# Moving two token turns of a router stage ahead of its positions products

## The diff under test

On TensorE all six token turns are issued ahead of the positions products, followed by one unread product into bank 6. Behind the positions products one unread product into bank 4 is left, where there were two. On VectorE the evictions of turns 4 and 5 are issued ahead of the slots computation instead of behind the first pick.

```diff
-            def idle(n):
-
-                for _ in range(n):
-                    give(mm(ps[4][:, :], ident, const[:, 0:512], start=True, stop=True))
+            def idle(bank):
+
+                give(mm(ps[bank][:, :], ident, const[:, 0:512], start=True, stop=True))
 
             def slots(l):
 
                 lr_turn(l)
-                for n in range(4):
+                for n in range(6):
                     tokens(l, n)
+                idle(6)
                 pe.wait_ge(sem("sel_ready"), l + 1)
                 at = ps[6]
...
                 last.then_inc(sem("pos_ps"), 1)
-                for n in range(4, 6):
-                    tokens(l, n)
-                idle(2)
+                idle(4)
...
             def slots(l):
 
+                for n in range(4, 6):
+                    tokens(l, n)
                 v.wait_ge(sem("sel_ready"), l + 1)
                 v.wait_ge(sem("pos_ps"), l + 1)
                 step(stt(slot[:, :, 0:NE], ps[6][:, 0:TT * NE].rearrange("p (t n) -> p t n", t=TT), NOWHERE, sel, ADD, MUL))
                 step(cp(slot[half_rows(1), 2, 0:NE], slot[half_rows(0), 2, 0:NE]))
                 picks(l, 0)
-                for n in range(4, 6):
-                    tokens(l, n)
```

## The program it belongs to

```python
g_val, g_idx = lax.top_k(g_prob, 1)
e_logits = jnp.take_along_axis(e_logits, g_idx[:, :, None], axis=1)[:, 0]
e_val, e_idx = lax.top_k(e_prob, EXPERT_TOPK)
weights = g_val * e_val / jnp.sum(e_val, axis=-1, keepdims=True)
expert = g_idx * EXPERTS_PER_GROUP + e_idx
combine = jnp.sum(jax.nn.one_hot(expert, N_EXPERTS, dtype=F32) * weights[..., None], axis=1)
...
act = jax.nn.silu(h1) * h3 * combine[:, :, None].astype(t.dtype)
y = jnp.einsum('tef,efd->td', act, w2)
```

## Where the time went without the edit

| what | value |
|---|---|
| median of 3 runs | 964.99 us (962.6 to 969.34) |
| profiled execution, its own time | 961.97 us |
| profiled execution, its span | 960.1 us |
| mean granted TensorE clock | 0.983 of full speed |
| busy: TensorE, VectorE, ScalarE | 906.2, 318.8, 173.2 us |
| DMA | 316.22 MB, mean 329 GB/s |

### Profiler output for the unedited kernel

How to read it: one execution, slowest core, us unless ns; L and a number is a source line. 1 busy time by engine, 2 the same in 40 slices (tenths; PEclk the granted TensorE clock), 3 DMA queues, 4 the chain that set the end, 5 groups by cost and what they waited for, 6 DMA issues and landing times.

```text
span 960.1 us, 13145 instructions
## 1 busy us (share of the span) xinstructions
PE 906.2 (94%) x5368; PEld 498.3 (52%) x5368; DVE 318.8 (33%) x797; ACT 173.2 (18%) x385; POOL 40.0 (4%) x68
## 2 busy tenths in 40 slices
PE   6999999998789899999999989999989999999995
PEld 3665665454556554444444457776664444444524
DVE  2231135446624531112111067468452111211015
ACT  3200000022412220111111040173122101111103
POOL 0000000003300000000000120000000000000020
PEclk9999999998999999999999999999989999999999
DMA  9966987887977559999999987233847999999992
GB/s 377 420 282 263 350 312 263 324 312 258 402 300 294 232 224 414 424 422 421 420 423 421 397 319 306 88 124 145 350 176 313 413 423 422 422 422 422 422 364 92
DMA packets 47623, 316.22 MB, mean 329 GB/s; under 512 B 5602, under 2 KB 6002, under 8 KB 12354
## 3 DMA queue, kind: packets, MB, share of 16 engines
q1 hardware_dynamic: 39456, 288.90, 74.0%
q0 software_dynamic: 6096, 22.30, 6.4%
q10 hardware_dynamic: 2002, 4.08, 1.2%
HBM read 303.84 MB, written 11.42 MB: 328 GB/s over the span
## 4 chain that ended last, share of the span: by engine, by line
PE 76%; DMA 10%; SPq 6%; DVE 5%; issue 2%; POOL 1%; ACT 1%; POOLq 0%; DVEq 0%
PE banks L822 26%; PE banks L1446 14%; PE banks L1491 8%; PE banks L1405 7%; SPq L421 6%; PE banks L899 4%; DMA ring<-in_ew 3%; DMA scr<-in_ew 3%; PE banks L831 2%; PE banks L886 2%; PE banks L1462 1%; DMA out_hgrn<-scr 1%; DMA scr<-in_v 1%; PE banks L907 1%; PE banks L939 1%
## 5 line engine op out<-in xcount | busy, mean ns | idle before, releaser
L822 PE MATMUL banks<-uT,ring 128*128 128x320 f32 x448 | 123.1, 434 | 2.6 <-DVE uT L1701 2.6
L1446 PE MATMUL banks<-ring,scr 128*64 128x512 f32 x512 | 113.0, 592 | 1.7 <-issue 1.7
L822 PEld LDWEIGHTS banks<-uT,ring 128*128 128x128 f32 x448 | 84.5, 190 | 42.0 <-issue 6.4
L1405 PEld LDWEIGHTS banks<-scr 128*128 128x128 f32 (+1 forms) x768 | 75.3, 190 | 14.7 <-issue 12.6
L1405 PE MATMUL banks<-scr 128*128 128x128 f32 (+1 forms) x768 | 81.4, 280 | 0.0
L1446 PE MATMUL banks<-scr 128*64 128x512 f32 x352 | 78.1, 593 | 3.3 <-DMA scr<-in_ew 3.3
L1446 PEld LDWEIGHTS banks<-ring,scr 128*64 128x64 f32 x512 | 37.5, 137 | 74.6 <-issue 74.3
L619 ACT ACTIVATE scr<-banks,mods 128x128 f32<-128x128 f32 x128 | 36.6, 369 | 172.9 <-PE banks L1405 172.9
L1924 DVE TENSOR_TENSOR scr<-scr,banks 128x512 f32<-128x512 f32 x16 | 11.0, 688 | 157.0 <-ACT scr L605 157.0
L1491 PE MATMUL banks<-scr,uT 128*64 128x512 f32 x256 | 57.1, 596 | 0.0
L822 PE MATMUL banks<-ring,uT 128*128 128x512 f32 x128 | 57.1, 599 | 0.0
(11 more groups left out here) (380 smaller groups left out, 924.7 us busy)
## 6 DMA issues: line engine op xcount, KB each, us to landing
ring<-in_ew SPq DMA_DIRECT2D x112, 1024.0 KB, 21.4
ring<-in_w SPq DMA_DIRECT2D x80, 1024.0 KB, 8.7
scr<-in_ew SPq DMA_DIRECT2D x80, 1024.0 KB, 18.9
scr<-in_v POOLq DMA_DIRECT2D x16, 256.0 KB, 10.5
yd<-uT POOLq DMA_DIRECT2D x8, 512.0 KB, 8.7
scr<-in_kT POOLq DMA_DIRECT2D x13, 256.0 KB, 9.0
out_hgrn<-scr SPq DMA_DIRECT2D x1, 2304.0 KB, 11.5
scr<-in_s POOLq DMA_DIRECT2D x1, 2048.0 KB, 9.2
```

Of the source, the lines that this page charges most:

```text
L822: last = mm(out, a, b, start=(first and i == 0), stop=(final and i == len(pairs) - 1))
L1405: ins = mm(ps[h][:, PAIR * j:PAIR * j + PAIR], utok[r, t, P * d:P * d + P], pick[r, t, :, :].rearrange("p e n -> p (e n)"), start=first, s ...
L1446: ins = mm(ps[bank][SLOTS * x:SLOTS * x + SLOTS, :], xe[:, kk, SLOTS * x:SLOTS * x + SLOTS], wab[SLOT[n]][:, x, kk % 4, :], start=(kk == 0 ...
```

## Measured

New time over old: 0.9925, so faster.

The changed kernel took 957.06 us (median of 20 runs, 954.25 to 963.32) against 965.88 us before (median of 20, 960.98 to 969.34). The ratio is 0.9925 with a 95% interval of 0.991 to 0.994: 0.0075 x 965.88 = 7.2 us faster, with the interval 5.8 to 8.7 us. The two medians as they stand are 8.8 us apart and the two means 8.0 us; the text goes by the ratio and its interval, here and for the experiments. The profiled execution has a span of 955.2 us.

What follows compares the result with a forecast made beforehand. The prediction took a serial VectorE-TensorE exchange ahead of the gather as the bound around the change. Savings of 3.4 + 4.8 = 8.2 us, 7.5 kept, gave 957.5 us, range 953.5 to 963.5.

Steps and rivals of the forecast that it cites:

- The gather will hang on the pick alone: Both router stages: gather waits only for the pick, whose compare ends 2.64 us after the positions start.
- Layer 0 saves 3.4 us, layer 1 4.8 us: Router stages: gather starts at an estimated 331.5 instead of 334.92 us, and 709.8 instead of 714.64 us.
- The clock matters in layer 1 only: Router stages: layer 1's longer path put down to clock 0.50 after TensorE idled; layer 0's saving to evictions and a product.
- The clock will stay up because the gap shrinks to about 1 us: Ahead of the positions: turns and one product placed in TensorE's idle time shrink it to about 1 us, avoiding half clock.
- the forecast's rival (gathers at half speed): Both layers: clock falls a little later, each gather takes 5.02 us more, ending at 967 us; no separate chance given.
- The gather itself stays at 5.02 us: Router stages: the gather's own duration is unchanged by the change, at 5.02 us.
- 0.7 us of the sum of 8.2 is kept back for evictions that come late: Router stages: of 8.2 us summed savings, 7.5 is kept, allowing for evictions that come slightly late.
- The gain reaches the end, because the weight loads restart with TensorE: Expert stage: loads, waiting up to 24.2 us for TensorE to release a ring buffer, start earlier by the same amount.

## Afterwards

### Why the prediction was right

957.5 us was forecast and 957.06 us measured, with a forecast range of 953.5 to 963.5. The gain has two causes of about the same size. One is that TensorE is kept busy ahead of the positions products, so that its granted clock stays at 2.4 GHz through the router stage. With three unread products added there and nothing else changed, the kernel was already 6.7 us faster than before [4.5 to 8.8], where the whole change gave 7.2 us [5.8 to 8.7]. The other is the shorter chain ahead of the gather. With the clock up, it takes 4.7 us from positions to gather in the old order and 2.7 us in the new.

The stage intervals take the gain apart, one profiled execution for each kernel. For layer 0 the time from positions to gather goes from 6.38 us to 4.74 with the gap filled in the old order (1.64 us, the clock), to 4.22 with the turns ahead, one product less in TensorE's queue and the evictions still behind the pick (0.52), and to 2.69 with the evictions ahead of the pick (1.53). For layer 1 it goes from 7.75 to 4.73 (3.02), 4.22 (0.51) and 2.69 (1.53). The sizes hold for steps taken in this order: while TensorE's queue ends last, an eviction moved ahead would gain nothing.

Point by point:

- *The gather will hang on the pick alone and start at 2.6 to 3 us behind the positions.* Right. It took 2.69 us in both layers, and the trace names the pick. With the evictions put back behind the pick it was 4.22 us.
- *Layer 0 saves 3.4 us, layer 1 4.8 us.* The profiles of the two kernels gave 3.69 and 5.06. But the second figure rests on one execution. The unchanged layer 1 took 7.75 us in one and 6.31 us in another, in which layer 0 alone had been changed. From 6.31 the saving is 3.6 us and the sum 7.3 us. How often layer 1 comes in either length is not known.
- *The clock matters in layer 1 only.* This step was incomplete, and it was the weak one. Layer 0's saving was put down to evictions and an unread product, but the clock had been down there too, at 0.51 of full speed from 331.8 to 334.5 us. What the gather waited for in layer 0 was TensorE's own queue (two unread products in 3.29 us at half clock, up to 335.1), not the evictions, which had ended at 332.66. Filling the gap alone gave layer 0 1.64 us. The sum was not harmed, as it was taken from start to start.
- *The clock will stay up because the gap shrinks to about 1 us.* The outcome was right and the size was off. The turns and the product filled about 2.5 us (1.45 and 1.1) and not 1.8, so the gap became 0.37 and 0.27 us. It was near 1 us only without the product ahead: there it was 1.42 and 1.33 us, and the clock fell in one of the two stages, where the gather took 6.35 instead of 5.12 us. That is a part of the forecast's rival (gathers at half speed); it did not come true in the changed kernel's trace.
- *The gather itself stays at 5.02 us, and 0.7 us of the sum of 8.2 is kept back for evictions that come late.* Neither was so, with little effect. The gather took 5.12 us in each layer. The evictions delayed nothing: the pick started 2.07 us behind the positions in layer 0, where it was 2.08 before. The two stages gave 8.75 us in the profiles, more than the 8.2 of the sum, and part of it did not show at the end: the two profiled spans differ by 4.9 us and the times by 7.2. That the forecast of 7.5 us lies so near the 7.2 is partly luck.
- *The gain reaches the end, because the weight loads restart with TensorE.* Right in the main. With layer 0 alone changed, 3.70 us less in its interval gave 4.0 us [1.7 to 6.2] in the time. The loads themselves took about 1 us longer in every profile with the new order in layer 0 (166.4 to 166.8 us from their restart to the resumed products, against 165.3 to 165.7 us), a loss that the forecast did not have and that this interval is too wide to show.

The Trainium skill, "TensorE: Matmul & The Clock Gate", section "What's actually happening", says that the array's clock is halved after idleness and that the same kernel can run different numbers of slow products in different runs. The traces agree on both: 0.50 to 0.51 behind gaps of 2.8 to 2.9 us, and 7.75 against 6.31 us for the same instructions. The Trainium skill, "TensorE: Matmul & The Clock Gate", section "Loop structure matters more than you think", has VectorE copy results out of PSUM while the next products already run, which keeps the clock up. The changed kernel has this form, and the clock was 1.00 in both layers. It was 1.00 too with the evictions put back behind the pick, so no run here shows that their place holds the clock.

One thing stays open. The kernel with the filled gap is 2.0 us per layer slower in its stages than the changed one (9.69 and 9.68 against 7.74 to the gather's end), and yet only 0.0006 x 965.88 = 0.6 us slower by the ratios, whose intervals overlap (2.0 us by the medians). Its mean granted clock over all its runs was higher, a median of 0.990 in 11 runs against 0.986 in 20 of the changed kernel, and 0.004 x 957 us is 3.8 us of TensorE's time, an estimate. Why the clock was higher outside the router stages wasn't tested. The 6.7 us of that run may thus hold some luck with the clock elsewhere. By the stage intervals alone the clock is worth 1.64 + 3.02 = 4.7 us, or 1.64 + 6.31 - 4.73 = 3.2 us with the other length of the unchanged layer 1. The evictions are worth 3.1 us and the shorter queue of TensorE 1.0 us. By the first the clock and the shorter chain (3.1 + 1.0 = 4.1 us) weigh about the same, the clock a little more; by the second the chain weighs more. Which of the two is the larger is not shown.

### What to carry to other kernels

Where TensorE waits a few microseconds on a short chain of another engine, move work that it must do anyway into the wait, and top it up with an unread product if a gap is left (the clock fell behind a gap of 1.33 us here, and not behind gaps of 1.42 and 1.75 us). The price of the gap is the half clock of what follows it, and it does not stand in the row of the wait. Read the granted clock of a stage by windows before you put its length down to instructions, and take the length of a stage behind such a gap from more than one execution: the same instructions took 7.75 and 6.31 us here. To take one unread product away behind the work, in the slow stretch, brought no measurable time.

### What the runs showed of the hardware

- A gap of 1.33 us with TensorE busy on both sides was followed by a half-clock stretch in one stage, and one of 1.42 us in the same execution was not. Gaps of 2.77 to 2.88 us ahead of the positions were followed by one in five stages of five, gaps of 0.21 to 0.37 us by none in seven. With the evictions put back behind the pick TensorE stood idle for another 1.75 us ahead of the gather, and the clock stayed at 1.00 in both layers. So the length of the gap alone does not decide it.
- The clock mostly does not fall in the gap but 1.6 to 2.5 us after it (read from windows of half a microsecond), in the middle of back-to-back products: so it was in five of the six router stages in which it fell. In the sixth, layer 1 of the kernel before, it was down at the first product behind the gap, which took 0.66 instead of 0.42 us. In the run with layer 0 alone changed the positions products behind a gap of 2.79 us ran at full speed in 1.36 us, and only the turns behind them were slow, 2.68 us where they take 1.62 us at full clock.
- The projection at the entry of layer 1 has two lengths, 77.77 or 79.2 to 79.5 us, in kernels that are identical there. TensorE stands idle for 2.56 us ahead of it in all seven profiles. Those of the second length, four of the seven, show a granted clock of 0.83 to 0.92 in the window from 572 to 582 us, the others 1.00. Over 32 runs of the kernel before, time and mean granted clock had a correlation of -0.70, so a good part of the spread between executions goes with the clock.
